# The last down projection by row tiles, and the running sums' first subtraction in another place

### What does this kernel compute?

```python
h = rms_norm(x, norm2_g)
f_gate, f_val = jnp.split(h @ w_up, 2, axis=-1)              # w_up: 1024 x 5632
f_gate, new_f = causal_dwconv(f_gate, st_f, dw_f)            # 3 taps
x = x + (jax.nn.silu(f_gate) * f_val) @ w_down               # w_down: 2816 x 1024
...
y = rms_norm(x, final_g)
```

### What was edited?

The last group's down projection is computed by row tile: the split hidden values of 128 rows are the stationary operand and the down weights, 512 output channels at a time, the moving one, so that the result has rows on the partitions. Before each tile's products TensorE transposes the stream's rows of that tile into two PSUM banks; ScalarE copies them into the output rows, and VectorE adds the two halves of the product to them there. Square and scaling then read the output rows in SBUF. Two pairs of banks alternate for the transposes and two for the products. The two joins of the running sums that stood between the additions stand ahead of them. The first subtraction moves from ahead of the first gate to behind the first scaled silu.

```diff
--- before.py
+++ after.py
@@ -267,7 +267,7 @@
 
         wo_part, added_part = sem("wo_part"), sem("added_part")
         value_part, ac_part, qhi_part, qlo_part = sem("value_part"), sem("ac_part"), sem("qhi_part"), sem("qlo_part")
-        last_added = sem("last_added")
+        last_added, rows_done = sem("last_added"), sem("rows_done")
 
         def last_wo(c):
             return (wo_part, c + 1) if c < CHUNKS - 1 else (unit_done, N_F)
@@ -276,10 +276,7 @@
             return (added_part, c + 1) if c < CHUNKS - 1 else (y_out, Y_F0)
 
 
-        LAST_BANKS = 4
-        TURN_BEFORE = [(1, 1), (1, 3), (1, 7), (2, 1), (2, 4), (2, 6)]
-        JOIN_AFTER = [(0, 2), (0, 5)]
-        NORM_AFTER = [(1, 4), (1, 6), (2, 2), (2, 4)]
+        TURN_AT, TILE_AT = [0, 2 * CHUNKS], [CHUNKS - 1, CHUNKS + 1]
 
         def rows3(ap):
             return ap.rearrange("p (c n) -> p c n", c=CHUNKS)
@@ -290,16 +287,13 @@
 
         B_STEPS = 8
         F_STEPS = 9
-
-        OUT_BANKS = [((S, 0), (Y, 1))[t % 2] for t in range(NT - T3)] + [(X, 0), (S, 0), (Y, 1)]
 
         def input_banks(t, rows):
             b = Y[:, 1:3, :] if t % 2 else S[:, :, :]
             return b.rearrange("p b (k n) -> p (b k) n", n=P)[:, :, 0:rows]
 
-        def output_banks(t):
-            b, first_bank = OUT_BANKS[t]
-            return b[0:TILES[t][2], first_bank:first_bank + 2, :].rearrange("p b n -> p (b n)")
+        def pair(first_bank, t):
+            return XYS[0:TILES[t][2], first_bank:first_bank + 2, :].rearrange("p b n -> p (b n)")
 
         w_in_cols = ins["w_in"].rearrange("l (k p) c -> p (l k) c", p=P)
         w_a_cols = ins["w_a_out"].rearrange("l (k p) c -> p (l k) c", p=P)
@@ -745,45 +739,40 @@
             pe.wait_ge(s_out, S_FST)
             pe.transpose(S[0:2 * H * KF, 0, 0:P], state[:, ST_F:], ident[:, :]).then_inc(s_full, 1)
 
-            def turn_output(t):
+            def turn_stream(t):
 
                 _, _, rows, c0 = TILES[t]
-                b, first_bank = OUT_BANKS[t]
                 if t == 0:
+                    pe.wait_ge(x_out, X_DL)
+                if t == 1:
                     pe.wait_ge(s_out, S_END)
-                used = [u for u in range(t) if OUT_BANKS[u] == OUT_BANKS[t]]
-                if used:
-                    pe.wait_ge(y_done, used[-1] + 1)
+                if t >= 2:
+                    pe.wait_ge(rows_done, t - 1)
+                pe.wait_ge(block_done, 9 if c0 + rows > P0 + HN else 7)
                 for k in range(KD):
-
-
-                    added = (t // T3) * KD + k + 1
-                    if b is X:
-                        added = max(added, CHUNKS * KD - LAST_BANKS + 1 + k // 4)
-                    pe.wait_ge(last_added, added)
-                    last = pe.transpose(b[0:rows, first_bank + k // 4, (k % 4) * P:(k % 4 + 1) * P],
+                    last = pe.transpose(XYS[0:rows, TURN_AT[t % 2] + k // 4, (k % 4) * P:(k % 4 + 1) * P],
                                         stream[:, k, c0:c0 + rows], ident[:, :])
                 last.then_inc(xt_done, 1)
 
 
             pe.wait_ge(wdlo_done, 2 * (G - 1) + 1)
             pe.wait_ge(qlo_done, Q_F + 1)
-            for c in range(CHUNKS):
-                pe.wait_ge(qlo_part, c + 1)
-                for m in range(KD):
-                    if (c, m) in TURN_BEFORE:
-                        turn_output(TURN_BEFORE.index((c, m)))
-                    j = c * KD + m
-                    if j >= LAST_BANKS:
-                        pe.wait_ge(last_added, j - LAST_BANKS + 1)
-                    elif j < CHUNKS:
-                        pe.wait_ge(x_out, X_DL)
+            for t, (_, _, rows, c0) in enumerate(TILES):
+                turn_stream(t)
+                pe.wait_ge(qlo_part, t // T3 + 1)
+                if t == 1:
+                    pe.wait_ge(ac_part, CHUNKS)
+                if t >= 2:
+                    pe.wait_ge(last_added, 2 * t - 2)
+                for c in range(2):
+                    out = XYS[0:rows, TILE_AT[t % 2] + c, :]
                     for k in range(2):
-                        last = products((X, Y)[j % LAST_BANKS // CHUNKS][:, j % LAST_BANKS % CHUNKS, 0:CUT_LEN[c]],
-                                        down_weights(k, m), (qf_hi, qf_lo), (CUTS[c], CUTS[c + 1]), k, k == 0, k == 1)
+                        q_high, q_low = qf_hi[:, k, c0:c0 + rows], qf_lo[:, k, c0:c0 + rows]
+                        w_high, w_low = wd_hi[:, k, c * MW:(c + 1) * MW], wk_lo[:, 2 * k + c, :]
+                        pe.matmul(out, q_high, w_high, start=k == 0, stop=False)
+                        pe.matmul(out, q_low, w_high, start=False, stop=False)
+                        last = pe.matmul(out, q_high, w_low, start=False, stop=k == 1)
                     last.then_inc(down_done, 1)
-            for t in range(NT - T3, NT):
-                turn_output(t)
 
 
         @block.scalar
@@ -1060,11 +1049,22 @@
                 act.activation(qf_hi[:, 1, CUTS[c]:CUTS[c + 1]], ac[:, CUTS[c]:CUTS[c + 1]], ACT.Copy).then_inc(qhi_part, 1)
             act.wait_ge(s_full, S_FST + 1 - SKIP)
             act.activation(state_rows[0:2 * H * KF, 3, :], S[0:2 * H * KF, 0, 0:P], ACT.Copy).then_inc(s_out, 1)
-            for t, (_, _, rows, _) in enumerate(TILES):
+            def stream_rows(t):
                 act.wait_ge(xt_done, NT + t + 1)
+                act.activation(out_rows[0:TILES[t][2], t, :], pair(TURN_AT[t % 2], t), ACT.Copy).then_inc(rows_done, 1)
+
+            def square_output(t):
+                rows = TILES[t][2]
+                act.wait_ge(last_added, 2 * t + 2)
                 act.wait_ge(ss_done, NT + t)
-                act.activation(sq_out[0:rows, :], output_banks(t), ACT.Square,
+                act.activation(sq_out[0:rows, :], out_rows[0:rows, t, :], ACT.Square,
                                accum_out=ss[0:rows, t:t + 1]).then_inc(ss_done, 1)
+
+            for t in range(NT):
+                stream_rows(t)
+                if t:
+                    square_output(t - 1)
+            square_output(NT - 1)
 
 
         @block.vector
@@ -1349,9 +1349,6 @@
             moments(S_MS, D, RMS_EPS)
             diagonals(stat_step, NT + 2)
 
-            dve.tensor_tensor(stream[:, 0:MH, P0 + HN:W], stream[:, 0:MH, P0 + HN:W], stream[:, MH:KD, P0 + HN:W],
-                              ALU.subtract).then_inc(block_done, 1)
-
 
             def gate(f, n):
                 dve.wait_ge(unit_done, n + 1)
@@ -1477,6 +1474,8 @@
                 for k in range(TAPS_F):
                     conv(2 * i, k)
                 scale_silu(2 * i)
+                if first:
+                    dve.tensor_tensor(C12, C12, C22, ALU.subtract).then_inc(block_done, 1)
                 if last:
                     dve.wait_ge(down_added, ND * (G - 1))
                     join(sum6[:, :, :], sum1[:, :, :], 2)
@@ -1525,31 +1524,32 @@
                 dve.wait_ge(qhi_part, c + 1)
                 sub(qf_lo[:, 1, part], ac[:, part], qf_hi[:, 1, part], qlo_part)
 
+            def add_stream(t):
+
+                rows = TILES[t][2]
+                dve.wait_ge(rows_done, t + 1)
+                for c in range(2):
+                    x = out_rows[0:rows, t, c * MW:(c + 1) * MW]
+                    dve.wait_ge(down_done, ND * (G - 1) + 2 * t + c + 1)
+                    dve.tensor_tensor(x, XYS[0:rows, TILE_AT[t % 2] + c, :], x, ALU.add).then_inc(last_added, 1)
+
             def final_norm(t):
-
                 rows = TILES[t][2]
                 dve.wait_ge(rs_done, NT + 2 + t + 1)
-                dve.scalar_tensor_tensor(out_rows[0:rows, t, :], output_banks(t), rs[0:rows, t:t + 1],
-                                         gf_row[0:rows, :], ALU.mult, ALU.mult).then_inc(y_done, 1)
-
+                x = out_rows[0:rows, t, :]
+                dve.scalar_tensor_tensor(x, x, rs[0:rows, t:t + 1], gf_row[0:rows, :], ALU.mult,
+                                         ALU.mult).then_inc(y_done, 1)
+
+            join(C12, sum6[:, :, :], 6)
+            join(C22, sum7[:, :, :], 7)
             dve.wait_ge(gf_in, 16)
-            for c in range(CHUNKS):
-                part = slice(CUTS[c], CUTS[c + 1])
-                for m in range(KD):
-                    j = c * KD + m
-                    dve.wait_ge(down_done, ND * (G - 1) + j + 1)
-                    dve.tensor_tensor(stream[:, m, part],
-                                      (X, Y)[j % LAST_BANKS // CHUNKS][:, j % LAST_BANKS % CHUNKS, 0:CUT_LEN[c]],
-                                      stream[:, m, part], ALU.add).then_inc(last_added, 1)
-                    if (c, m) in JOIN_AFTER:
-                        dve.wait_ge(last_added, j + 1)
-                        n = JOIN_AFTER.index((c, m))
-                        join((C12, C22)[n], (sum6, sum7)[n][:, :, :], 6 + n)
-                        dve.wait_ge(block_done, 8 + n)
-                    if (c, m) in NORM_AFTER:
-                        final_norm(NORM_AFTER.index((c, m)))
```

(10 more changed lines are left out.)

### What did one profiled run look like?

How to read it: one execution, slowest core, us unless ns; L and a number is a source line. 1 busy time by engine, 2 the same in 40 slices (tenths; PEclk the granted TensorE clock), 3 DMA queues, 4 the chain that set the end, 5 groups by cost and what they waited for, 6 DMA issues and landing times.

```text
span 1450.7 us, 22390 instructions
## 1 busy us (share of the span) xinstructions
PE 1423.8 (98%) x9014; PEld 1414.2 (97%) x9014; DVE 1006.1 (69%) x1141; ACT 340.4 (23%) x369; POOL 32.1 (2%) x57
## 2 busy tenths in 40 slices
PE   6999999999999999999999999999999999999997
PEld 5999999999999999999999999999999999999996
DVE  5575899855752224336977878787878878787896
ACT  5321111111253223215303021211112121213012
POOL 3000000000000000001000000000000000000001
PEclk9999999999999999999999999999999999999999
DMA  5211111011112222111111111111111010111113
GB/s 187 59 43 44 44 44 44 29 44 43 44 59 87 66 64 65 44 44 45 44 45 44 58 43 43 43 43 43 49 38 58 29 58 29 58 58 44 44 35 124
DMA packets 107900, 77.20 MB, mean 53 GB/s; under 512 B 2469, under 2 KB 101527, under 8 KB 107863
## 3 DMA queue, kind: packets, MB, share of 16 engines
q1 hardware_dynamic: 106631, 72.22, 16.2%
q10 hardware_dynamic: 1232, 4.46, 0.9%
HBM read 72.04 MB, written 4.63 MB: 53 GB/s over the span
## 4 chain that ended last, share of the span: by engine, by line
PE 92%; DVE 5%; issue 1%; ACT 1%; DMA 0%; POOL 0%; DVEq 0%; SPq 0%
PE XYS L474 76%; PE XYS L710 5%; PE XYS L711 5%; PE XYS L712 5%; DVE res L1468 1%; DVE tf L1372 1%; PE XYS L530 1%; PE XYS L637 1%; PE XYS L764 0%; DMA xr<-in_x_prompt 0%; DVE out_rows L1532 0%; DVE res L1541 0%; DVE sum L1468 0%; DVE wf_lo L1073 0%; PE XYS L603 0%
## 5 line engine op out<-in xcount | busy, mean ns | idle before, releaser
L474 PE MATMUL XYS<-h_hi,w_hi 128*128 128x364 f32 (+2 forms) x2112 | 694.3, 329 | 4.1 <-issue 2.4
L474 PE MATMUL XYS<-h_lo,w_hi 128*128 128x364 f32 (+2 forms) x2112 | 693.5, 328 | 0.0
L474 PEld LDWEIGHTS XYS<-h_hi,w_hi 128*128 128x128 f32 x2112 | 397.8, 188 | 5.8 <-issue 3.3
L474 PEld LDWEIGHTS XYS<-h_lo,w_hi 128*128 128x128 f32 x2112 | 397.4, 188 | 0.5 <-issue 0.5
L474 PE MATMUL XYS<-h_hi,w_lo 128*128 128x364 f32 (+1 forms) x1056 | 347.1, 329 | 0.0
L474 PE MATMUL XYS<-h_hi,wf_lo 128*128 128x364 f32 (+3 forms) x1056 | 346.5, 328 | 0.0
L800 ACT ACTIVATE w_hi<-w_raw 128x1024 fp32r<-128x1024 f32 (+1 forms) x104 | 103.4, 994 | 583.2 <-PE XYS L474 392.1
L1073 DVE TENSOR_TENSOR w_lo<-w_raw,w_hi 128x1024 fp32r<-128x1024 f32 (+1 forms) x60 | 64.8, 1081 | 193.5 <-ACT w_hi L800 193.5
L474 PEld LDWEIGHTS XYS<-h_hi,w_lo 128*128 128x128 f32 x1056 | 198.8, 188 | 0.0
L474 PEld LDWEIGHTS XYS<-h_hi,wf_lo 128*128 128x128 f32 x1056 | 198.2, 188 | 0.0
L1126 DVE SCALAR_TENSOR_TENSOR res<-mid,cols,res 128x1118 f32<-128x1118 f32 (+1 forms) x120 | 165.9, 1382 | 18.1 <-DVE res L1126 17.8
(11 more groups left out here) (166 smaller groups left out, 1384.5 us busy)
## 6 DMA issues: line engine op xcount, KB each, us to landing
w_raw<-in_w_up SPq DMA_DIRECT2D x44, 512.0 KB, 3.7
w_raw<-in_w_in SPq DMA_DIRECT2D x36, 512.0 KB, 3.7
wk<-in_w_down SPq DMA_DIRECT2D x11, 1024.0 KB, 4.8
xr<-in_x_prompt SPq DMA_DIRECT2D x8, 512.0 KB, 4.4
xr<-in_x_prompt ACTq DMA_DIRECT2D x8, 512.0 KB, 4.2
w_raw<-in_w_o SPq DMA_DIRECT2D x8, 512.0 KB, 3.4
out_y_prompt<-out_rows SPq DMA_DIRECT2D x8, 512.0 KB
w_raw<-in_w_b_out SPq DMA_DIRECT2D x8, 256.0 KB, 2.6
```

The source lines that it names most:

```text
L474: done = pe.matmul(dst, w, act[:, k, cols[0]:cols[1]], start=(first and p == 0), stop=(last and p == 2))
```

### What were the times without the change?

| what | before |
| --- | --- |
| median of 3 runs (lowest to highest) | 1452.51 us (1452.24 to 1453.0) |
| the profiled execution: its time, its span | 1452.88 us, 1450.7 us |
| busy share of the span: TensorE, VectorE, ScalarE, GpSimd | 98%, 69%, 23%, 2% |
| granted TensorE clock, mean | 0.999 |
| first product of the last group's down projection starts | 1406.86 us |
| one addition of 384 columns on VectorE, last group | 0.55 us |
| GpSimd's two operations of one row tile's factor | 0.20 and 0.56 us |
| last transposes end; last scaling on VectorE ends | 1442.78 us; 1446.14 us |

### Faster or slower?

New time over old: 1.0024, so close to no change.

| what | before | after |
| --- | --- | --- |
| median (lowest to highest) | 1452.84 us (1451.75 to 1453.31, 12 runs) | 1456.16 us (1455.42 to 1456.94, 12 runs) |
| ratio, 95% interval | | 1.0024, 1.0016 to 1.0032 |
| span of the profiled execution | 1450.7 us | 1454.0 us |
| TensorE's wait ahead of the fourth feed-forward unit | 1.5 us | 3.7 us |
| first product of the last down projection starts | 1406.86 us | 1410.51 us |

The kernel became 0.24% slower, 3.3 us; the forecast was 3.0 us. The last rows already say where: all of it is there before the last down projection begins, and the row-tiled tail is a little shorter, not longer, than the old one.

A forecast was written before the change was run, and what follows sets the result against it. The prediction took TensorE (98% busy) to bound the kernel and added +2.4 us for the moved subtraction and +0.6 us for the tail to 1452.5 us, giving 1455.5 us, range 1453.2 to 1457.8.

The forecast's parts named there:

- the subtraction was free where it stood: Ahead of the first gate: VectorE idles 4.47 us after the 2.42 us subtraction, so taking it away there returns nothing.
- in its new place it lengthens TensorE's wait: Behind the first scaled silu: the low weights' split comes about 2.4 us later, TensorE's wait grows from 1.5 to 3.9 us.
- the move costs 2.4 us in all: First subtraction's move: the longer TensorE wait is absorbed by no later wait of the following groups, cost +2.4 us.
- the tail costs 0.6 us: Row-tiled last down projection: the closing chain ends at 1446.8 us against 1446.14 before, cost +0.6 us.
- tile costs of 3.6 us: Tail: a row tile costs TensorE about 2.75 us for 12 products of 512 columns, 3.6 with its transposes.
- the wait of the third row tile behind the two joins: Tail: joins delay tile 0's addition to about 1415.9 us; tile 2, which takes its banks, loses some 1.8 us.
- an end of the last scaling at 1446.8 us: Tail's closing chain: the last tile's addition stands behind tile 7's norm, about 10 us after tile 7, hence 1446.8 us.
- the old tail's end: Kernel before: 1446.14 us, the mark against which the new tail's 1446.8 us was set.
- The sum: Whole kernel: 1452.5 + 2.4 (move) + 0.6 (tail) = 1455.5 us.
- The way in which it might not have been slower: Tail: closing chain overlaps better, TensorE's 2.5 us earlier end reaches the output and cancels the longer wait, about 1452.9 us.
- TensorE's old end: Tail of the kernel before: TensorE through at 1442.8 us, against near 1440.3 forecast for the new tail.

### Why was the prediction right in its sum, and which two of its terms were off?

**The main cause: the moved subtraction, by TensorE's longer wait and by the clock that falls behind it.** With the subtraction alone moved, in the old kernel, the time rose from 1452.41 to 1456.92 us (ratio 1.0031, 1.0018 to 1.0043); with the subtraction alone put back, in the changed kernel, it was 1452.14 us (0.9996, 0.9987 to 1.0005). In the traces the move costs 3.7 us, and everything else in the change, the row-tiled tail, returns about 0.5 us, which the times cannot tell from nothing.

**That the subtraction was free where it stood: right.** The forecast read 4.47 us of idle time between it and the first gate, and concluded that taking it away there returns nothing. After, the gate starts at 687.69 us (687.59 before), with 6.81 us of idle time ahead of it. What the gate waits for is not on VectorE.

**That in its new place it lengthens TensorE's wait: right, 2.2 us for the 2.4 forecast.** From the scaled silu to the split of the low weights for TensorE's fourth unit (the fourth of the gate and value products of the feed-forward block) VectorE works in order without a gap, and TensorE already waited 1.5 us for that split; the wait became 3.7 us. The first block sum of the hidden values, the weight sums and the split all slid behind 2.42 us of work that is needed only one group later.

**That the move costs 2.4 us in all: too small; it costs about 3.7.** The step that failed took the price of a wait as its length. After 3.7 us without work the granted clock of the changed kernel read 0.50, the lower of TensorE's two levels, and the first matmuls of 360 columns came every 0.30 us instead of every 0.165; thirteen of them started within 3.62 us instead of 2.08, another 1.54 us. When TensorE of the changed kernel was given matmuls of no use for 2.8 us of that wait, the clock stayed at 1.00, the split came no sooner, and the time was 1454.05 us, 1.6 us over the kernel before (1.0011, 1.0002 to 1.0020) instead of 3.3. So it is the idleness that brings the clock down, and the clock is 1.5 us of the loss. The Trainium skill, page "TensorE: Matmul & The Clock Gate", Part 1, says the same in general: throttled is the default state, and activity lifts it; by its Terms section half of the throttled time is lost. The stretch from 706.97 to about 710.4 us would give an estimate of 1.7 us by that rule; the trace has 1.54.

**That the tail costs 0.6 us: wrong, it returns about 0.5.** From the first product of the last down projection to the end of the span the row-tiled tail took 43.49 us, the old one 43.84; with the subtraction put back it took 43.58. From TensorE's last instruction that both kernels have ahead of it, which leaves the new tail's first transposes on the tail's side, it took 44.47 us after, 45.04 before, and 44.57 with the subtraction put back. The forecast of the new tail itself held: tile costs of 3.6 us (3.67 measured), the wait of the third row tile behind the two joins 1.8 us (1.4 measured), and an end of the last scaling at 1446.8 us, which with the 3.65 us of the later start makes 1450.45 (1450.73 measured). Two small slips in it cancel: its twelve products of 512 columns cost 2.8 us a tile, as its own 1.05 us for six of 384 gives, and not 2.75, some 0.4 us over eight tiles, and the wait was 0.4 us shorter. What failed was the old tail's end: 1446.14 us was taken for the end of the last scaling, because the last operation of that name in the chain of waits ended there. That was the last full tile's; the scaling of the half tile, the ninth, with 64 rows, followed it, to 1447.33 us, shown on the chain only as VectorE's queue. The new chain was set against a mark 1.2 us too early; against 1447.33 us the same forecast, 1446.8 us, would have been a gain of 0.5 us.

**The sum: right.** The forecast had +2.4 and +0.6, the runs show about +3.7 and -0.5: 3.0 forecast, 3.3 measured. That the total came out is luck: the two misses, 1.3 us and 1.1 us, nearly cancelled, and the total is no evidence for either term.

**The way in which it might not have been slower.** The forecast held it possible that TensorE's earlier end in the tail, 2.5 us by its sum, reaches the output. It took 1442.78 us for TensorE's old end, again the last full tile's; with the half tile it was 1443.92 us. TensorE does end earlier in the tail: its last product ends about 1444.6 us, 34.1 us after the first one, where the last transposes before ended 37.1 us after it (1443.92 - 1406.86). But from there to the end of the last scaling it is 6.1 us now (1450.73 - 1444.6) and 3.4 before (1447.33 - 1443.92). Of the 3 us that TensorE saves, the closing chain takes 2.7 back: the additions of the half tile start 1.5 us late (1446.07 - 1444.6), behind the scaling of the last full tile on VectorE, and take 1.3 us, which the old chain did not have there; from their end on it is 3.4 us, as long as from the end of the transposes before. The cause of that length is read from the order in the trace; no run reversed it.

### What carries over to other kernels?

Here work taken from an idle stretch of one engine returned nothing, and put into a stretch without gaps, ahead of what the bounding engine already waited for, it cost nearly its full length (2.2 of 2.42 us) and the clock on top: look for an existing wait of that engine behind the new place before moving anything. Price a wait of TensorE not by its length alone but also by whether the clock still reads 1.00 behind it; here 2.2 us of extra wait cost 3.7 us. And before a new chain is set against an old end, count the operations in a row of the timeline (x2) and check that the last one is the last tile's; and compare two tails from an instruction that both kernels have.

### What did the runs show of the hardware that was not expected?

An idle stretch of 3.7 us in the midst of some 700 us of dense matmuls was enough to bring TensorE's granted clock to 0.50 for about 3.4 us, in both profiled kernels that had it (the changed one, and the one before with the subtraction alone moved); behind waits of 1.5 us (the kernel before) and 0.9 us (the changed one, its wait filled with matmuls) it stayed at 1.00. At the lower level matmuls of 360 columns came every 0.30 us, at the upper every 0.165, a factor of 1.8.
